# The delta rule's triangular inverse: 64 changed columns a level, and a transposed copy by transposes

**Profile.** One profiled execution on the slowest core, in us unless ns is written; L12 is line 12 of the kernel. 1 busy time (PEld: TensorE's weight loads), 2 busy tenths in 40 slices (PEclk: granted clock), 3 DMA queues, 4 the chain that ended last, 5 costly groups with the idle time before them and its releaser, 6 DMA issues.

```text
span 1382.9 us, 15517 instructions
## 1 busy us (share of the span) xinstructions
PE 1243.6 (90%) x5649; PEld 947.2 (68%) x5649; DVE 632.3 (46%) x1163; ACT 502.5 (36%) x812; POOL 497.5 (36%) x410
## 2 busy tenths in 40 slices
PE   5998857999968988889999999799799999989997
PEld 2766645555547976666666777587588888878884
DVE  3677365566566643144444467551543433320004
ACT  3367334232263022353333344642543333311112
POOL 3344523233262014343222143154255544544440
PEclk9899978899998998999999999999999999999998
DMA  8564655444200000222111112023233333322201
GB/s 198 107 116 107 163 142 152 106 153 152 92 31 1 1 1 12 92 61 66 58 60 62 61 61 91 33 91 91 61 91 91 91 99 109 96 91 85 97 30 62
DMA packets 108484, 116.36 MB, mean 84 GB/s; under 512 B 4456, under 2 KB 97066, under 8 KB 108426
## 3 DMA queue, kind: packets, MB, share of 16 engines
q1 hardware_dynamic: 99376, 86.58, 23.3%
q0 software_dynamic: 7760, 27.79, 6.2%
q10 hardware_dynamic: 1290, 1.22, 0.3%
HBM read 113.46 MB, written 2.12 MB: 84 GB/s over the span
## 4 chain that ended last, share of the span: by engine, by line
PE 54%; issue 13%; POOL 11%; DVE 10%; DMA 6%; ACT 5%; SPq 0%; POOLq 0%; ACTq 0%; DVEq 0%
PE bank L628 13%; PE bank L630 12%; PE bank L629 12%; POOL wlo L424 11%; DMA ada_w<-w_ada 4%; PE bank L776 3%; PE bank L799 3%; PE bank L784 2%; PE bank L892 2%; DMA raw<-w_in 1%; PE bank L890 1%; PE bank L663 1%; DVE conv L1498 1%; ACT whi L1101 1%; PE bank L881 1%
## 5 line engine op out<-in xcount | busy, mean ns | idle before, releaser
L424 POOL TENSOR_TENSOR wlo<-raw,whi 128x512 fp32r<-128x512 f32 x312 | 421.9, 1382 | 573.2 <-ACT whi L1101 573.1
L628 PE MATMUL bank<-h_hi,whi 128*128 128x512 f32 x1016 | 421.7, 415 | 39.3 <-DVE h_lo L1404 28.6
L630 PE MATMUL bank<-h_hi,wlo 128*128 128x512 f32 x1016 | 404.0, 398 | 0.0
L629 PE MATMUL bank<-h_lo,whi 128*128 128x512 f32 x1016 | 403.8, 397 | 0.0
L628 PEld LDWEIGHTS bank<-h_hi,whi 128*128 128x128 f32 x1016 | 195.4, 192 | 120.9 <-issue 59.8
L630 PEld LDWEIGHTS bank<-h_hi,wlo 128*128 128x128 f32 x1016 | 195.4, 192 | 42.8
L629 PEld LDWEIGHTS bank<-h_lo,whi 128*128 128x128 f32 x1016 | 196.1, 193 | 40.7 <-issue 3.5
L1101 ACT ACTIVATE whi<-raw 128x2048 fp32r<-128x2048 f32 (+1 forms) x79 | 150.1, 1899 | 183.6 <-PE bank L630 181.1
L1210 ACT ACTIVATE pT_a<-bank 128x128 f32<-128x128 f32 (+2 forms) x80 | 32.4, 405 | 234.1 <-PE bank L784 234.1
L1482 DVE SCALAR_TENSOR_TENSOR ada_acc<-ada_w,small,ada_acc 128x1024 f32<-128x1024 f32 x42 | 61.3, 1459 | 61.0 <-DMA ada_w<-w_ada 60.7
L628 PE MATMUL bank<-ffn_hi,whi 128*128 (+1 forms) x176 | 70.5, 400 | 4.1 <-DVE ffn_lo L1404 4.1
(11 more groups left out here) (278 smaller groups left out, 1634.2 us busy)
## 6 DMA issues: line engine op xcount, KB each, us to landing
raw<-w_in SPq DMA_DIRECT2D x66, 512.0 KB, 5.2
ada_w<-w_ada POOLq DMA_DIRECT2D x48, 512.0 KB, 4.7
raw<-w_up SPq DMA_DIRECT2D x44, 512.0 KB, 4.7
raw<-w_down SPq DMA_DIRECT2D x22, 512.0 KB, 4.1
raw<-w_out SPq DMA_DIRECT2D x16, 512.0 KB, 4.6
x_tok<-x SPq DMA_DIRECT2D x4, 512.0 KB, 7.9
toe<-bias_rows POOLq DMA_DIRECT2D x8, 256.0 KB, 6.2
raw<-w_branch_swa SPq DMA_DIRECT2D x4, 512.0 KB, 3.5
```

What stands on the lines that cost most here:

```text
L424: ins = pool.tensor_tensor(wlo[s][:, c], raw[s][:, c], whi[s][:, c].bitcast(F32), ALU.subtract)
L628: pe.matmul(ps, wh, h_hi, start=start, stop=False)
L629: pe.matmul(ps, wh, h_lo, start=False, stop=False)
L630: return pe.matmul(ps, wl, h_hi, start=False, stop=stop)
```

**Timings so far.**

- time, median of 3 runs: 1381.89 us (1380.76 to 1385.37)
- the profiled execution's own time: 1384.7 us, its span 1382.9 us
- TensorE busy (share of the span): 1243.6 us (90%)
- VectorE busy: 632.3 us (46%)
- ScalarE busy: 502.5 us (36%)
- GpSimd busy: 497.5 us (36%)
- the chain that ended last: TensorE 54%, issue 13%, GpSimd 11%, VectorE 10%, DMA 6%, ScalarE 5%
- products of the six levels, TensorE busy, lines 881, 890, 892: 26.2, 22.4 and 25.6 us
- mask and the two subtractions, VectorE busy, lines 1670, 1675, 1676: 16.0, 13.8 and 16.4 us

**Computes.**

```python
a_mat = jnp.where(tril_strict, jnp.einsum('bhnid,bhnjd->bhnij', kb, kc) * decay, 0.0)
l_mat = a_mat + jnp.eye(CHUNK, dtype=a_mat.dtype)
u = lax.linalg.triangular_solve(l_mat, vc * bc[..., None], left_side=True, lower=True, unit_diagonal=True)
w = lax.linalg.triangular_solve(l_mat, kb * jnp.exp(gc)[..., None], left_side=True, lower=True, unit_diagonal=True)
```

**Modification.** Level l merges blocks of `2 << l` columns, and of each pair of blocks only the first one's columns change. The first product, the mask and the correction of X now take only these 64 of the 128 columns, with strided views, and P1 holds them densely. The last level, which makes only XT, computes only the 64x64 corner that changes. In the other levels XT is no longer corrected by a product and a subtraction. TensorE transposes the new X into PSUM (`back`) and ScalarE copies it into XT. The two Silu activations, which ScalarE ran ahead of the levels, now stand between its copies, behind levels 1 and 3.

```diff
--- before.py
+++ after.py
@@ -255,6 +255,18 @@
 
             return ap.rearrange("p (h i) -> p h i", h=4)[:, :, ::-1]
 
+        HALF = P // 2
+
+        def first_of(ap, l):
+
+            return ap.rearrange("p h (n s b) -> p h n s b", s=2, b=2 << l)[:, :, :, 0, :]
+
+        def in_blocks(ap, l):
+            return ap.rearrange("p h (n b) -> p h n b", b=2 << l)
+
+        def halves(ps, l):
+            return in_blocks(ps[:, 0:4 * HALF].rearrange("p (h i) -> p h i", h=4), l)
+
         def each(ap):
 
             return ap.rearrange("p (o i) -> p o i", o=1).to_broadcast([P, 4, P])
@@ -878,19 +890,33 @@
                     pe.wait_ge(S["dn_dtb"], 4)
                     pe.wait_ge(S["dn_xt0"], 8)
                 for h in range(DN_H):
-                    mm = pe.matmul(bank[c % 2][:, h * P:(h + 1) * P], AT[:, c, h, :], X[:, c, h, :], start=True, stop=True)
+                    mm = pe.matmul(halves(bank[c % 2], l)[:, h], AT[:, c, h, :], first_of(X[:, c], l)[:, h], start=True, stop=True)
                 mm.then_inc(S["dn_p1"], 1)
 
             def prod2(l, c):
                 pe.wait_ge(S["dn_p1s"], 4 * l + c + 1)
                 if l * 4 + c >= 2:
                     pe.wait_ge(S["dn_upd"], 4 * l + c - 1)
+                if l >= 1:
+                    pe.wait_ge(S["dn_xtc"], 4 * (l - 1) + c + 1)
                 for h in range(DN_H):
                     if l < N_LVL - 1:
-                        pe.matmul(bank[2 + c % 2][:, h * P:(h + 1) * P], XT[:, c, h, :], P1[:, c, h, :], start=True, stop=True)
+                        mm = pe.matmul(bank[2 + c % 2][:, h * HALF:(h + 1) * HALF], XT[:, c, h, :], P1[:, c, h, 0:HALF], start=True, stop=True)
+                    else:
+                        if h == 0 and c < 2:
+                            pe.wait_ge(S["dn_xtc"], 4 * (l - 1) + c + 3)
+                        mm = pe.matmul(bank[4 + c % 2][0:HALF, h * HALF:(h + 1) * HALF], P1[:, c, h, 0:HALF], XT[:, c, h, HALF:P],
+                                       start=True, stop=True)
+                mm.then_inc(S["dn_z"], 1)
+
+            def back(l, c):
+
+                pe.wait_ge(S["dn_upd"], 4 * l + c + 1)
+                if l * 4 + c >= 2:
+                    pe.wait_ge(S["dn_xtc"], 4 * l + c - 1)
                 for h in range(DN_H):
-                    mm = pe.matmul(bank[4 + c % 2][:, h * P:(h + 1) * P], P1[:, c, h, :], XT[:, c, h, :], start=True, stop=True)
-                mm.then_inc(S["dn_z"], 1)
+                    mm = pe.transpose(bank[4 + c % 2][:, h * P:(h + 1) * P], X[:, c, h, :], ident)
+                mm.then_inc(S["dn_xtr"], 1)
 
             for l in range(N_LVL):
                 prod1(l, 0)
@@ -898,6 +924,10 @@
                     if c + 1 < TT:
                         prod1(l, c + 1)
                     prod2(l, c)
+                    if c >= 1 and l < N_LVL - 1:
+                        back(l, c - 1)
+                    if c == 0 and l >= 1:
+                        back(l - 1, TT - 1)
 
             for c in range(TT):
                 pe.wait_ge(S["dn_upd"], 4 * (N_LVL - 1) + c + 1)
@@ -1253,10 +1283,17 @@
 
             for T in range(29, 33):
                 evac(act, T)
-            act.activation(zs[:, :, :], zs[:, :, :], ACT.Silu).then_inc(S["gate_silu"], 1)
-            act.activation(gate[:, :, :], gate[:, :, :], ACT.Silu).then_inc(S["gate_silu"], 1)
+            for l in range(N_LVL - 1):
+                for c in range(TT):
+                    act.wait_ge(S["dn_xtr"], 4 * l + c + 1)
+                    act.activation(XT[:, c], four(bank[4 + c % 2][:, :]), ACT.Copy).then_inc(S["dn_xtc"], 1)
+                if l == 1:
+                    act.activation(zs[:, :, :], zs[:, :, :], ACT.Silu).then_inc(S["gate_silu"], 1)
+                if l == 3:
+                    act.activation(gate[:, :, :], gate[:, :, :], ACT.Silu).then_inc(S["gate_silu"], 1)
             act.preload_act_table_set("natural_log_exp_and_others")
             for c in range(TT):
+                act.wait_ge(S["dn_uw"], c + 1)
                 act.wait_ge(S["dn_uw"], c + 1)
                 act.activation(kbe[:, c], four(bank[7][:, :]), ACT.Copy).then_inc(S["dn_w"], 1)
 
@@ -1667,13 +1704,18 @@
 
             def masked(l, c):
                 dve.wait_ge(S["dn_p1"], 4 * l + c + 1)
-                dve.tensor_tensor(P1[:, c], four(bank[c % 2][:, :]), each(m(C_LVL + l)), ALU.mult).then_inc(S["dn_p1s"], 1)
+                dve.tensor_tensor(in_blocks(P1[:, c, :, 0:HALF], l), halves(bank[c % 2], l), first_of(each(m(C_LVL + l)), l), ALU.mult)\
+                    .then_inc(S["dn_p1s"], 1)
 
             def update(l, c):
                 dve.wait_ge(S["dn_z"], 4 * l + c + 1)
                 if l < N_LVL - 1:
-                    dve.tensor_tensor(X[:, c], X[:, c], four(bank[2 + c % 2][:, :]), ALU.subtract)
-                dve.tensor_tensor(XT[:, c], XT[:, c], four(bank[4 + c % 2][:, :]), ALU.subtract).then_inc(S["dn_upd"], 1)
+                    x = first_of(X[:, c], l)
+                    dve.tensor_tensor(x, x, halves(bank[2 + c % 2], l), ALU.subtract).then_inc(S["dn_upd"], 1)
+                else:
+                    x = XT[0:HALF, c, :, HALF:P]
+                    dve.tensor_tensor(x, x, bank[4 + c % 2][0:HALF, 0:4 * HALF].rearrange("p (h i) -> p h i", h=4), ALU.subtract)\
+                        .then_inc(S["dn_upd"], 1)
 
             for l in range(N_LVL):
                 masked(l, 0)
```

**Estimate beforehand.** The prediction took TensorE to bound the inverse's levels: halved groups save 18.9 us and added waits take back 1 us, so 1381.9 - 18 = 1364 us. The range was 1358 to 1373 us.

**Outcome.** New time over old: 1.0212, so slower.

The changed kernel takes 1411.99 us (median of 4 runs, 1407.32 to 1416.65), the kernel before 1382.39 us beside it. The ratio is 1.0212, with a 95% interval from 1.0169 to 1.0255. The prediction of 1364 us, faster, is wrong in its direction and by 48 us.

A forecast was written before the change was run, and what follows sets the result against it.

The forecast's parts named there:

- TensorE bounds the levels: In the inverse's window TensorE sets the time: busy 59.04 of 60.00 us, VectorE 41.17, ScalarE 0.00.
- The clock: In the inverse's window, the clock was read as granted in full; no separate term in the sum.
- A pass of 64 columns takes 62 ns, so 48 groups are each 0.394 us shorter, 18.9 us in all: First product and correction of X: a halved group of eight passes lasts 0.50 us, not 0.89; 18.9 us off the path.
- The rival that the prediction named: Halved groups: loading 128 weight rows sets the 111 ns pitch, groups keep 0.89 us, kernel about 1383 us; no own chance.
- The last level's groups are halved: Sixth level: its two groups are both halved, counted at 0.50 us each instead of 0.89.
- Four transposes cost eight passes, 0.89 us: Five levels: four 128-column transposes replace the product correcting the transposed copy, again eight passes, again 0.89 us.
- VectorE's work shrinks, ScalarE's copy and the Silus run beside TensorE, the waits stay small: In the levels: VectorE three operations to two half-sized, ScalarE copy about 0.60 us beside TensorE; waits and Silus cost 1 us.
- After the levels all shifts forward: Behind the inverse: everything starts earlier, with DMA and GpSimd idle and weights waiting; no extra time counted.

**Why the prediction was wrong.**

**The main cause is TensorE's clock.** In the changed kernel the granted clock stands at 0.50 for all of the 94.6 us of the six levels; before, it was at 0.50 for about 6 us of 65.9 and at 1.00 behind that. Both kernels come to the levels at half (0.50 in the 2.6 us ahead of them), after TensorE has waited 4.96 us for ScalarE and 1.54 us for VectorE within the 10 us ahead of them. Before, the passes of 128 columns that follow brought the clock up. In the changed kernel 16 of the 20 passes of a chunk and level stream 64 columns (halved passes) and 4 (the transposes) stream 128, and with that work the clock didn't rise, though TensorE's records show it busy all the time. A pass then lasts 213 ns instead of 111. The changed kernel has 432 passes of that kind and 32 with 64 columns of weights, so 432 x 0.213 = 92 us and 32 x 0.11 = 3.5 us: 95.5 us, and 94.6 us were measured. At the full clock, with the 112 and 59 ns a pass that bursts of 128 and 256 such passes took (added behind the levels of the kernel before, one execution), they would be an estimated 50 us.

That it is the clock and not the amount of work is shown by two kernels. With 128 columns put back in level 0 alone, the clock rose 3.8 us into that level and stayed full through the five halved levels, the levels took 51.9 us and the kernel 1366.32 us, 45.7 us less than the changed one. With every transpose issued twice, 80 passes more, the clock rose after 11.2 us and the kernel took 1381.50 us. A chance of timing hardly explains the difference: the mean granted clock over the span was 0.915 to 0.922 in all four runs of the changed kernel and 0.939 to 0.952 in all ten of the one with doubled transposes. So the halved mix kept a full clock for 41.6 us and, from half, didn't get one in 94.6 us. What exactly decides it isn't settled. With the same 16 halved passes but 8 full ones a chunk instead of 4 (the halved columns alone, XT by its product, 1384.49 us) the clock rose after 12.6 us, and with 12 of 20 passes full (128 columns put back in the first product, 1371.16 us) after 6 us.

The prediction, point by point:

- *TensorE bounds the levels.* Right before and after: it is busy for 59.04 and 60.00 of 60 us, and the others wait for it.
- *The clock.* The sum took a granted clock of 1.00 for the changed work because it was 1.00 in the rows of before. This is the step that failed, and it wasn't named as a risk. The range had no room for it: half clock on the same passes is worth 45 us (94.6 us measured, 50 us estimated at the full clock).
- *A pass of 64 columns takes 62 ns, so 48 groups are each 0.394 us shorter, 18.9 us in all.* Wrong, a second step that failed. In bursts at the full clock 64 moving columns on 128 columns of weights take 112 ns a pass, the same as 128 on 128. With the halved columns alone the kernel took 1384.49 us against 1381.56 (ratio 1.0017, 0.9997 to 1.0036). The mistake was to read a pitch from a single pair of starts, 0.06 us apart, behind one 66-column pass. Eight passes in a row in one group, or 128 in a burst, show what follows what. The rival that the prediction named, the weight load as what sets the pitch, came true for this term; it was priced at 1383 us, with the clock taken as full there too. The Trainium skill, "TensorE: Matmul & The Clock Gate", section "LDWEIGHTS (loading the stationary operand)", says that a weight load's time goes by the columns of the weights and not by its rows. The bursts agree for the columns: 112 ns with 128 columns of weights and 59 ns with 64, at 64 moving columns. No run here varies the rows.
- *The last level's groups are halved.* Half right. The first product's time isn't. The second one's is, because there the weights are the 64 columns of P1 as well: 59 ns a pass in a burst.
- *Four transposes cost eight passes, 0.89 us.* Wrong in the other direction. A transpose is one pass, a product two (128 transposes and 64 products of 128 columns both took about 14 us in those bursts), and four transposes take 0.44 us at the full clock. That is 20 x 0.45 = 9 us that the prediction left out, and nearly the whole of what the change can win by its passes; the last level adds 1.7 us, and a group of eight halved passes took 0.84 us in places, not 0.89. With the transposes alone, all columns at 128, the kernel took 1375.12 us, 0.9954 of the time before (0.9933 to 0.9974).
- *VectorE's work shrinks, ScalarE's copy and the Silus run beside TensorE, the waits stay small.* Right: over the levels VectorE went from 42.55 to 19.86 us of work, and no wait of TensorE shows in them. It counts for little: TensorE had been without work for only 1 of 65.9 us there.
- *After the levels all shifts forward.* Right in kind. With 128 columns in level 0 alone the levels are 14.0 us shorter and the kernel 16.8 us; with the change as it is, the 28.7 us go the other way to the end.

The kernel with level 0 at 128 columns took 1366.32 us, close to the 1364 us of the forecast. That closeness is luck: two errors offset each other in it. Of the 18.9 us for the halved groups only the last level's 1.7 us and a little more are there, and 9 us of the transposes, which the sum left out, stand in their place. Of its 14.0 us in the levels, 10.7 us are the transposes and the last level; about 1 us are waits that are gone, and about 1 us is a clock that rose 3.8 us into the levels and not 5.6 (one trace each).

The Trainium skill, "TensorE: Matmul & The Clock Gate", section "Part 4: PE-mode transpose", says that the full clock doesn't engage for transposes, beside its figures for bf16. If so, the transposes would bring down the clock or add nothing to its rise. The trace doesn't agree: 128 float32 transposes in a row kept the clock at 1.00 for 14.0 us, and four more of them a chunk made it rise.

**What to carry to other kernels.**

With float32 products of one weight load each, look at the wider of moving and weight columns before cutting one of them. Here 64 on 128 took 112 ns, 128 on 64 took 110 ns and only 64 on 64 took 59 ns, so to shorten such a pass the cut must take both. Where a product only makes a transposed copy, a transpose of one pass can stand for its two (here 0.44 us for four, not 0.89). Price a cut in TensorE's work twice, at either level of its clock, wherever the stretch begins at half: work that is thinner but as long in records may not bring the clock up, as here in 94.6 us. Where a stretch of thin work follows a wait, dense work ahead of it can be worth more than the whole cut: one level left at 128 columns gave 45.7 us here, where the cut was forecast to give 18.

**What the runs showed of the hardware that was not expected.**

- The clock that the work began with stayed. The same five levels ran at 0.50 to their end when they began at half, and at 1.00 for all their 41.6 us when they began at full.
- TensorE's busy share doesn't tell it: 60.00 of 60 us busy at 0.50.
- At the half clock a pass with 128 columns of weights takes 213 ns and one with 64 on 64 about 110 ns; at the full clock 112 and 59 ns. The weight loads slow down with the clock as well: one record of 128 columns is 333 ns long at half and 192 ns at full.
- More work can be faster: 80 passes added, 30.5 us less.
